# One decoder layer on eight cores: where attention, output projection and weight stores stand in the program

## The chip, the cores and the metric

The kernel runs on the 8 cores of one Trainium2 chip. Each core computes the whole layer for one of the 8 sequences of the batch, with its own copies of all weights in HBM; no core sends anything to another. The metric is the device time of the slowest core in microseconds (us). Engine names: PE is TensorE (PEld its weight loads), DVE is VectorE, ACT is ScalarE, POOL is GpSimd, SP is SyncE. SP and POOL compute nothing here: they issue DMAs. A name with a q behind it (SPq) is an engine's sequencer.

## What is computed

```python
def reference(x, ...):                       # x: (8, 4096, 1024) float32
    h = rms_norm(x, ffn1_norm_g)
    x = x + 0.5 * swiglu(h, ffn1_w_gate, ffn1_w_up, ffn1_w_down)   # 1024 -> 2816 -> 1024
    h = rms_norm(x, mix_norm_g)
    z_a, q, k_c, v_c, k_s, v_s, k_w, v_w, g = split(h @ w_in)
    y_a = gmlp_mixer(gelu(z_a), ...)         # u * (tril(W_s) v + b) in chunks of 128 positions
    y_b = nsa_mixer(q, ..., rel_bias)        # gated sum of three attentions, 8 heads in 2 groups
    x = x + concatenate([y_a, y_b]) @ w_out
    h = rms_norm(x, ffn2_norm_g)
    x = x + 0.5 * swiglu(h, ffn2_w_gate, ffn2_w_up, ffn2_w_down)
    return rms_norm(x, final_norm_g)
```

`nsa_mixer` takes queries in 32 chunks of 128. For a chunk it attends to compressed keys (one per 16 positions), to the 16 best of the 64-position blocks (chosen by the compressed scores), and to a window of 512 positions, each with a bias that depends on the distance alone (`rel_bias`, 32 buckets per head). A chunk below 8 has at most 16 blocks behind it, so that all of them are among its 16 best.

## The kernel before

**Tiling.** A sequence is 8 blocks of 512 tokens (`TB`); activations stand feature by feature, 128 partitions by 512 tokens. A matmul is 128x128 by 128x512. There are 16 feed-forwards, two per block: an even one (0, 2, ...) before the block's mixer, an odd one after it. Each has 22 pairs of `gate` and `up` (8 matmuls each), then 8 output tiles of `dn` (22 matmuls each).

**Order.** `plan()` writes one list of steps, and the five engine programs walk it, so the list sets the order on every engine. `merged(A, B, end)` mixes two lists by weight: B is through when A is at the share `end`. The stages, named here by block b:

- F0: the first feed-forward alone, 26 to 175 us of the profile.
- X_b: a feed-forward merged with the attention of block b. X_0 is 229 to 401 us, X_3 ends at 1548 us. Attention's list ends at 0.95 of the feed-forward; the last step is `ytr`, which turns the last chunk's result with 4 small matmuls into `yT` (L909), and ACT copies it out (`yc`, L1083).
- the turn between X_b and the next stage, written by `between(b)`: the output projection `om` (8 tiles of 8 matmuls, L921, halves k 0 to 3 reading the gMLP part of `yT` and k 4 to 7 the attention part), its addition to x on DVE (`oa`, L1343), and six tiles of the input projection of block b+1 (`pj`, L757).
- Z_b: the rest of the projection, the compression `cw` and the gMLP of block b, merged with a feed-forward (b from 1 to 6). Z_2 is 809 to 988 us.

**A norm** is 8 squares on ACT (`sq`, L967), 7 additions on DVE (`add`, L1147), one matmul with ones (`ones`, L710), Ln and Exp on ACT (L971, L975), and 8 multiplications on DVE (`hn`, L1160). The one that the next projection needs ("post") runs at the end of the feed-forward: all eight `hn` stand ahead of `om` on DVE. A second one, of x after `om` ("n3"), adds up along with `oa`; its `ones` stands behind the second `pj`.

**Weights** go through ten buffers W0 to W9 in the order of use; use i takes buffer i mod 10, and must wait until use i-10 has been consumed. The weights in HBM are float32. On the first two uses POOL loads them with a cast to bf16 (L1401); at the second SP also stores the bf16 tile in HBM (`scr_...`, L1478), and from then on SP loads that copy (L1486). So casts with stores fill X_0 (feed-forward 2) and Z_2 (feed-forward 3), casts alone F0 and Z_1. Both queues work in order: SP's store waits for the cast to land (`q.wait_ge(*landed(u))`), and each later load of SP stands behind it. A buffer that was stored is loaded again only when its store has landed.

**Tables.** In F0 the bias tables are made from `rel_bias`: eight float32 matmuls (L702), one per head, each spreads a head's 512 values over 128 partitions; ACT copies and writes each to `fsc` in HBM (256 KB), and 24 loads read them back shifted by one element per partition. POOL loads the 0/1 rows that mark a key's block (`KS<-c_erows`, two loads of 512 KB), in the order of uses right ahead of the cast for `dn` tile 4 of F0.

**Selection** for a chunk and group: DVE's `p1` and `p2` (8 small operations), PE's `nst` (L903) and ACT's `qm`.

## Time and profile before

| what | us |
|---|---|
| median of 3 runs (3204.88 to 3208.29) | 3206.26 |
| profiled execution, its own time | 3212.06 |
| span of its slowest core (8 cores: 3187.8 to 3210.5) | 3210.5 |
| PE busy | 2971.8 (93% of the span) |
| ACT busy | 1583.8 (49%) |
| DVE busy | 1417.5 (44%) |
| chain that ended last: PE / DMA / DVE / ACT | 74% / 10% / 5% / 5% |

How to read it: PE is nearly the whole chain, so time can come from PE's own work and from its idle time, stage by stage. The view by stretches gives per stage how long PE was busy, the granted clock of PE (1.00 is 2.4 GHz, 0.5 would be 1.2 GHz all through), the share of the 16 DMA engines that was taken, and what they moved. The share can go a little over 1, since packets of two queues overlap.

### The profile page before, as it was taken

Reading aid. Unit: us, or ns where it says so; the run is one execution under the profiler, and the core shown is the slowest. Engines: PE = TensorE matmul, PEld = TensorE weight load, DVE = VectorE, ACT = ScalarE, POOL = GpSimd, SP = SyncE. Lnnn points to the kernel's source line nnn. Section 1 sums busy time; section 2 is a strip of 40 time slices with the busy share of each in tenths; the row PEclk is TensorE's granted clock in tenths of the full one; section 3 lists DMA queues with packets and bytes.
Section 4 is the critical chain, followed back from the end, with each engine's and each line's share of the span. In section 5 each row is a group of like instructions: output and inputs, shape, how many; then the busy total and the mean of one; then the engine's idle time right before and its main releaser. Section 6 shows DMA issues by size and latency. Waiting matters only on the chain.

```text
span 3210.5 us, 59215 instructions; the slowest of 8 cores (3187.8 to 3210.5 us)
## 1 busy us (share of the span) xinstructions
PE 2971.8 (93%) x19322; PEld 1435.4 (45%) x19322; DVE 1417.5 (44%) x3036; ACT 1583.8 (49%) x2829; POOL 232.1 (7%) x440
## 2 busy tenths in 40 slices
PE   6979889999779999999899998999999999899997
PEld 2334334444334444445444554445544455355533
DVE  4345353555225544453535425354254442533153
ACT  2243242445214554366524775257752677578731
POOL 2221213011110100000000100001000000000000
PEclk9999999999889999999999999999999999999999
DMA  9989999547795443534354423634245332422254
GB/s 180 168 163 216 218 166 166 124 146 183 155 211 143 143 133 117 163 106 120 107 167 133 132 83 115 187 95 132 81 139 167 87 100 77 131 65 70 75 148 126
DMA packets 236434, 436.39 MB, mean 136 GB/s; under 512 B 29515, under 2 KB 52043, under 8 KB 234860
## 3 DMA queue, kind: packets, MB, share of 16 engines
q1 hardware_dynamic: 176172, 317.33, 33.4%
q0 software_dynamic: 56256, 112.05, 20.0%
q10 hardware_dynamic: 3712, 3.21, 0.4%
q8 instruction: 169, 2.77, 0.4%
...
## 4 chain that ended last, share of the span: by engine, by line
PE 74%; DMA 10%; DVE 5%; ACT 5%; issue 4%; POOL 0%; SPq 0%; DVEq 0%; ACTq 0%; POOLq 0%
PE psb L743 17%; PE psb L720 16%; PE psb L730 16%; PE psb L869 9%; PE psb L895 5%; PE psb L871 4%; PE psb L757 3%; DMA W<-wu 3%; PE psb L921 2%; DMA W<-wd 2%; DMA W<-scr_w 1%; DMA scr_wu<-W 1%; PE psb L773 1%; DMA W<-wfm 1%; DMA W<-scr_wfm 1%
## 5 line engine op out<-in xcount | busy, mean ns | idle before, releaser
L1073 ACT ACTIVATE PT<-psb 128x512 bf16<-128x512 f32 x1452 | 835.0, 598 | 474.6 <-PE psb L871 238.5
L720 PE MATMUL psb<-hF,W 128*128 128x512 bf16 x2816 | 765.5, 383 | 15.8 <-DVE hF L1160 6.1
L730 PE MATMUL psb<-hF,W 128*128 128x512 bf16 x2816 | 757.1, 382 | 14.2 <-DVE actT L1182 7.8
L743 PE MATMUL psb<-actT,W 128*128 128x512 bf16 x2816 | 716.6, 383 | 11.6 <-DMA W<-wd 11.1
L1166 DVE SCALAR_TENSOR_TENSOR th<-th,psb 128x512 f32<-128x512 f32 x352 | 241.4, 686 | 584.5 <-ACT th L982 584.1
L982 ACT ACTIVATE th<-psb 128x512 f32<-128x512 f32 x352 | 210.2, 597 | 583.0 <-PE psb L720 574.5
L869 PE MATMUL psb<-QS,KS 128*128 128x512 bf16 x1056 | 398.9, 380 | 10.5 <-ACT PT L1073 10.5
L720 PEld LDWEIGHTS psb<-hF,W 128*128 128x128 bf16 x2816 | 257.0, 98 | 281.2 <-issue 47.3
L895 PEld LDWEIGHTS psb<-Vs,PT 128*128 128x128 bf16 x4224 | 265.2, 98 | 258.7 <-issue 30.0
L730 PEld LDWEIGHTS psb<-hF,W 128*128 128x128 bf16 x2816 | 257.5, 98 | 271.2 <-issue 35.2
L743 PEld LDWEIGHTS psb<-actT,W 128*128 128x128 bf16 x2816 | 254.6, 98 | 262.0 <-issue 31.5
L1182 DVE TENSOR_TENSOR actT<-th,psb 128x512 bf16<-128x512 f32 x352 | 241.3, 686 | 204.9 <-PE psb L730 200.9
L895 PE MATMUL psb<-Vs,PT 128*128 128x65 bf16 x4224 | 300.1, 193 | 9.3 <-ACT PT L1073 6.6
L757 PE MATMUL psb<-hP,W 128*128 128x512 bf16 x768 | 201.0, 383 | 32.6 <-DMA W<-scr_wfm 19.9
L1187 DVE SCALAR_TENSOR_TENSOR xb<-psb,xb 128x512 f32<-128x512 f32 x128 | 88.2, 689 | 311.0 <-PE psb L743 310.9
...
L869 PEld LDWEIGHTS psb<-QS,KS 128*128 128x128 bf16 x1056 | 102.7, 97 | 73.2 <-issue 12.6
L967 ACT ACTIVATE hP<-xb 128x512 bf16<-128x512 f32 x128 | 77.1, 625 | 113.9 <-DVE xb L1187 113.9
L757 PEld LDWEIGHTS psb<-hP,W 128*128 128x128 bf16 x768 | 73.5, 98 | 127.9 <-issue 44.6
L921 PE MATMUL psb<-yT,W 128*128 128x512 bf16 x512 | 118.0, 393 | 3.2 <-DMA W<-wo 3.0
L967 ACT ACTIVATE hF<-xb 128x512 bf16<-128x512 f32 x128 | 74.2, 623 | 85.1 <-DVE xb L1343 84.0
L869 PE MATMUL psb<-QS,KW 128*128 128x512 bf16 x300 | 114.5, 382 | 0.7 <-ACT PT L1073 0.7
(160 smaller groups left out, 2482.2 us busy)
## 6 DMA issues: line engine op xcount, KB each, us to landing
W<-scr_wg SPq DMA_DIRECT2D x264, 256.0 KB, 2.8
W<-scr_wu SPq DMA_DIRECT2D x264, 256.0 KB, 2.9
W<-scr_wd SPq DMA_DIRECT2D x192, 256.0 KB, 2.7
W<-wg POOLq DMA_DIRECT2D x88, 256.0 KB, 11.6
W<-wu POOLq DMA_DIRECT2D x88, 256.0 KB, 11.6
...
W<-scr_wfm SPq DMA_DIRECT2D x72, 256.0 KB, 4.3
W<-wd POOLq DMA_DIRECT2D x64, 256.0 KB, 12.2
```

Source lines behind the costliest of these rows:

```text
L720: mm = pe.matmul(psb[bank_of["gate", n, f]][:, :], lhsT=wt[:, k, :], rhs=hF[:, k, :], start=k == 0, stop=k == 7)
L730: mm = pe.matmul(psb[bank_of["up", n, f]][:, :], lhsT=wt[:, k, :], rhs=hF[:, k, :], start=k == 0, stop=k == 7)
L743: mm = pe.matmul(psb[bank_of["dn", n, d]][:, :], lhsT=wt[:, f - 8 * s, :], rhs=actT[:, f, :], start=f == 0, stop=f == NF - 1)
L757: mm = pe.matmul(psb[bank_of["pj", b, j]][:, :], lhsT=wt[:, k, :], rhs=hP[:, k, :], start=k == 0, stop=k == 7)
L869: mm = pe.matmul(bank[:, :], lhsT=lhsT, rhs=rhs, start=True, stop=not tabs)
L895: mm = pe.matmul(bank[:, wid * h:wid * h + wid], lhsT=PT[t % 4][:, 128 * h:128 * h + 128], rhs=v, start=tile.first and h == 0, stop=False, ...
L921: mm = pe.matmul(psb[bank_of["om", b, d]][:, :], lhsT=wt[:, k, :], rhs=yT[:, k, :], start=k == 0, stop=k == 7)
L967: act.activation(out=norm_source(ni)[:, k, :], in_=xb[b % 3][:, k, :], func=AF.Square).then_inc(*S["sq"].up(ni, k))
L982: act.activation(out=th[i % 3][:], in_=psb[bank_of["gate", n, f]][:, :], func=AF.Tanh, scale=0.5).then_inc(*S["th"].up(n, f))
L1073: act.activation(out=PT[t % 4][:, :], in_=psb[bank_of["sc", t]][:, :], func=AF.Exp, scale=0.125).then_inc(*S["ex"].up(t))
L1166: v.scalar_tensor_tensor(out=th[i % 3][:], in0=th[i % 3][:], scalar=1.0, in1=psb[bank_of["gate", n, f]][:, :], op0=ALU.add, op1=ALU.mult). ...
L1182: v.tensor_tensor(out=actT[:, f, :], in0=th[i % 3][:], in1=psb[bank_of["up", n, f]][:, :], op=ALU.mult).then_inc(*S["act"].up(n, f))
```

## The change

- Attention's list is merged with `end` 1 instead of 0.95, and `ytr`, `yc` move out of it into `between`.
- `om` is cut into two halves. The first halves of tiles 0 to 2 stand right behind the feed-forward, then the post norm's `ones`, the first half of tile 3, `ytr`, and all the rest. The eight `hn` of the post norm now stand on DVE behind `oa` of tiles 0 to 3, two each. The tiles of `om` take PSUM banks by a fixed list, and the post norm's sum takes bank 4.
- The stores of the bf16 copies move from SP to POOL: at use i POOL waits until the cast of use i-6 has landed, issues its store, and only then the cast of use i.
- With no stores ahead of it, SP's load of block 2's x (`xb2`, 2 MB) stands right behind the stores of the token weights instead of behind four weight stores of X_0.
- The tables: one float32 matmul for all heads, one write of 16 KB, six loads in place of 24 with the same bytes; the rows are reversed (`turned`).
- `KS` is loaded in two parts: a quarter where it stood, the rest at the end of Z_1.
- For chunks below 8, DVE's selection, `nst` and `qm` are left out, and the first two loads of `selm`.

```diff
@@ -282,9 +283,6 @@
-        G.append((1, root(post)))
-        for k in range(4):
-            G.append((1, [("hn", post, 2 * k), ("hn", post, 2 * k + 1)]))
@@ -352,7 +350,7 @@
-            waiting.extend({"c": [("p1",) + u, ("p2",) + u, ("p3",) + u], "w": [("wc",) + u], "s": [("sw",) + u]}[tile.kind])
+            waiting.extend({"c": [("p1",) + u] + [("p2",) + u] * (u[0] >= 8) + [("p3",) + u], "w": [("wc",) + u], "s": [("sw",) + u]}[tile.kind])
@@ -377,6 +375,8 @@
     def mask(u):
+        if u[0] < 8:
+            return
         while any((TILES[t].c, TILES[t].g, TILES[t].kind) == (*u, "c") for t in lag):
@@ -426,9 +425,16 @@
     n3 = 4 * b + 2
-    if b >= 0:
+    if b < 0:
+        L += root(1) + scaled(1)
+    else:
...
+        L += [("om", b, d, 0) for d in range(3)] + (root(4 * b + 5) if b < 7 else [])
+        L += [("om", b, 3, 0), ("ytr", 4 * b + 3), ("yc", 4 * b + 3)]
         for d in range(8):
-            L += [("om", b, d), ("oa", b, d)] + square(n3, d)
+            L += ([("om", b, d, 0)] if d > 3 else []) + [("om", b, d, 1), ("oa", b, d)] + square(n3, d)
+            if d < 4 and b < 7:
+                L += [("hn", 4 * b + 5, 2 * d), ("hn", 4 * b + 5, 2 * d + 1)]
     if b == 7:
@@ -451,22 +457,21 @@
-    for h in range(8):
-        A[40 + 8 * h][1].append(("tab", h))
-    for i in range(24):
-        A[112 + 4 * i][1].append(("tabl", i))
+    A[64][1].append(("tab",))
+    for i in range(6):
+        A[112 + 16 * i][1].append(("tabl", i))
...
-            L += [("beside", "attention")] + merged(A, attention_groups(b), 0.95) + [("beside", "projection")]
+            L += [("beside", "attention")] + merged(A, attention_groups(b), 1) + [("beside", "projection")]
...
-    L += merged(ffn_groups(15, pre=27, post=31), [], 1)
+    L += merged(ffn_groups(15, pre=27, post=31), [], 1) + root(31) + scaled(31)
@@ -637,7 +645,8 @@
-    TABLES = [(TD, 256, 511, 128), (TS1, 384, 511, 128), ((TCn[0:16], TCn[32:48]), 353, 496, 16)]
...
+    TABLES = [(TD, 129, 1, 128), (TS1, 257, 1, 128), ((TCn[0:16], TCn[32:48]), 113, 16, 16)]
@@ -647,7 +656,8 @@
-        return [(ident[:, :], t) for t in key_tables(tile)]
+        rows = ident if tile.keys == tile.c - 4 else turned
+        return [(rows[:, :], t) for t in key_tables(tile)]
@@ -694,16 +704,14 @@
-        def tab(h):
-            if h == 0:
-                q.wait_ge(*S["csp"].all())
-                q.wait_ge(*S["memset"].at("rbx"))
-            claim(("tab", h), "Z", "tabcp", h)
-            pe.matmul(psb[bank_of["tab", h]][:, :], lhsT=rbx[:, h:h + 1].to_broadcast([33, 128]), rhs=ohs,
-                      start=True, stop=True).then_inc(*S["tabmm"].up(h))
+        def tab():
+            q.wait_ge(*S["csp"].all())
+            q.wait_ge(*S["memset"].at("rbx"))
+            claim("tab", "Z", "tabcp")
+            pe.matmul(psb[bank_of["tab"]][0:8, :], lhsT=rbx, rhs=ohs, start=True, stop=True).then_inc(*S["tabmm"].up())
...
-            claim(("ss", ni), "M" if ni % 4 == 2 else "S" if len(rings["A"]) == 2 else "A", "ln", ni)
+            claim(("ss", ni), 4 if ni % 4 == 1 and ni > 1 else "M" if ni % 4 == 2 else "S" if len(rings["A"]) == 2 else "A", "ln", ni)
@@ -852,8 +860,11 @@
-                q.wait_ge(*S["cer"].all())
-                q.wait_ge(*S["qm"].at(tile.c, g))
+                q.wait_ge(*S["cer0" if b < 2 else "cer1"].all())
+                q.wait_ge(*S["qk"].at(b, 11))
+                if tile.c >= 8:
...
+                    q.wait_ge(*S["qm"].at(tile.c, g))
@@ -910,16 +921,18 @@
-        def om(b, d):
-            claim(("om", b, d), "M", "oa", b, d)
-            q.wait_ge(*landed(("om", b, d)))
+        def om(b, d, half):
+            if half == 0:
+                claim(("om", b, d), [0, 1, 5, 6, 7, 3, 4, 2][d], "oa", b, d)
+                q.wait_ge(*landed(("om", b, d)))
+                q.wait_ge(*S["gm"].at(b, 3))
+            else:
+                q.wait_ge(*S["yc"].at(4 * b + 3))
...
-            q.wait_ge(*S["gm"].at(b, 3))
-            for k in range(8):
-                if k >= 4:
-                    q.wait_ge(*S["yc"].at(4 * b + 3))
+            for k in range(4 * half, 4 * half + 4):
...
-            mm.then_inc(*S["om"].up(b, d))
+            if half:
+                mm.then_inc(*S["om"].up(b, d))
@@ -928,18 +941,17 @@
-        def tab(h):
-            q.wait_ge(*S["tabmm"].at(h))
-            act.copy(out=xb[2][:, h, :], in_=psb[bank_of["tab", h]][:, :]).then_inc(*S["tabcp"].up(h))
-            q.wait_ge(*S["tabcp"].at(h))
-            act.dma_start(out=fsc.ap()[h], in_=xb[2][:, h, :]).then_inc(*S["fst"].dma(h))
+        def tab():
+            q.wait_ge(*S["tabmm"].at())
+            act.copy(out=xb[2][0:8, 0, :], in_=psb[bank_of["tab"]][0:8, :]).then_inc(*S["tabcp"].up())
+            q.wait_ge(*S["tabcp"].at())
+            act.dma_start(out=fsc.ap(), in_=xb[2][0:8, 0, :]).then_inc(*S["fst"].dma())
...
-            st, hh = i // 4, i % 4
-            table, off, step, np_ = TABLES[st % 3]
-            act.dma_start(out=stage[st][0:np_, 128 * hh:128 * hh + 128],
-                          in_=bass.AP(fsc, (st // 3 * 4 + hh) * 65536 + off, [[step, np_], [1, 128]])).then_inc(*S["tabld"].dma(st, hh))
+            table, off, step, np_ = TABLES[i % 3]
+            act.dma_start(out=stage[i][0:np_, :].rearrange("p (h q) -> p h q", h=4),
+                          in_=bass.AP(fsc, i // 3 * 4 * 512 + off, [[step, np_], [512, 4], [1, 128]])).then_inc(*S["tabld"].dma(i))
@@ -1273,6 +1285,8 @@
+            if c < 8:
+                return
@@ -1360,9 +1376,11 @@
-        def block_rows():
+        def block_rows(part):
...
+            ks = slice(2 * TB, T) if part else slice(0, 2 * TB)
             for g in range(2):
-                p.dma_start(out=KS[g][64 * (1 - g):64 * (1 - g) + 64, :], in_=dr["c_erows"]).then_inc(*S["cer"].dma(g))
+                p.dma_start(out=KS[g][64 * (1 - g):64 * (1 - g) + 64, ks], in_=dr["c_erows"][:, ks]).then_inc(*S["cer%d" % part].dma(g))
@@ -1384,11 +1402,17 @@
             if u == ("dn", 0, 4, 0):
-                block_rows()
+                block_rows(0)
+            if u == ("gate", 4, 4):
+                block_rows(1)
             if u == ("pj", 0, 7):
...
                 store_and_load(0)
+            if i >= 6 and USES[i - 6] in BY_CAST and is_stored(USES[i - 6]):
+                q.wait_ge(*landed(USES[i - 6]))
+                src, dst = weight(USES[i - 6], scr)
+                p.dma_start(out=src, in_=dst).then_inc(*S["Wst%d" % ((i - 6) % NW)].dma(i - 6))
             if u not in BY_CAST:
@@ -1443,7 +1467,6 @@
-            load_block_constants(0)
@@ -1469,13 +1492,9 @@
-            if u[0] == "pj" and u[1] and u[2] == 8:
+            if u[0] == "pj" and u[1] >= 2 and u[2] == 8:
...
-                if is_stored(u):
-                    src, dst = weight(u, scr)
-                    q.wait_ge(*landed(u))
-                    sp.dma_start(out=src, in_=dst).then_inc(*S["Wst%d" % (i % NW)].dma(i))
```

On SP in Z_2, at the first loads of `cw` (scr_w1) and around them. W0 to W9 are the buffers, `scr_wg2` and `scr_wu2` the stored copies of feed-forward 3's gate and up. Before:

```order
L1478 DMA scr_wg2<-W6 128x1024
L1478 DMA scr_wu2<-W7 128x1024
L1478 DMA scr_wg2<-W8 128x1024
L1478 DMA scr_wu2<-W9 128x1024
L1486 DMA W0<-scr_w1 128x1024
L1478 DMA scr_wg2<-W1 128x1024
L1486 DMA W2<-scr_w1 128x1024
L1478 DMA scr_wu2<-W3 128x1024
L1478 DMA scr_wg2<-W4 128x1024
L1486 DMA W5<-scr_w1 128x1024
```

and now:

```order
L1505 DMA W5<-scr_wfm 128x1024
L1505 DMA W2<-scr_wfm 128x1024
L1505 DMA W0<-scr_w1 128x1024
L1505 DMA W2<-scr_w1 128x1024
L1505 DMA W5<-scr_w1 128x1024
L1505 DMA W7<-scr_w1 128x1024
L1505 DMA W0<-scr_wfm 128x1024
```

The loads of `cw` and `pj` follow each other on SP, and the stores have gone to POOL, where they stand between casts.

On PE at the end of X_3 (L743 is `dn`, L869 attention scores, L895 their weighting of values, L909 `ytr`, L710 `ones`, L921 `om`, L757 `pj`). Before:

```order
L895 MATMUL psb<-Vs,PT 128x65 x8
L743 MATMUL psb<-actT,W 128x512 x2
L909 MATMUL psb<-ident,ybb 128x128 x4
L743 MATMUL psb<-actT,W 128x512 x22
L710 MATMUL psb<-hP,onesm 128x512
L921 MATMUL psb<-yT,W 128x512 x64
L757 MATMUL psb<-hP,W 128x512 x16
L710 MATMUL psb<-hF,onesm 128x512
```

and now (the same operations are L751, L880, L906, L920, L718, L933 and L765):

```order
L906 MATMUL psb<-Vs,PT 128x65 x8
L751 MATMUL psb<-actT,W 128x512 x2
L906 MATMUL psb<-Vs,PT 128x65 x4
L933 MATMUL psb<-yT,W 128x512 x12
L718 MATMUL psb<-hP,onesm 128x512
L933 MATMUL psb<-yT,W 128x512 x4
L920 MATMUL psb<-ident,ybb 128x128 x4
L933 MATMUL psb<-yT,W 128x512 x48
L765 MATMUL psb<-hP,W 128x512 x16
L718 MATMUL psb<-hF,onesm 128x512
```

`ytr` has moved from ahead of the last 22 `dn` matmuls to behind 16 of `om`, and `ones` from ahead of `om` to behind 12 of it.

On DVE at the same place (L1338 ends the last chunk, L1147 is `add`, L1160 `hn`, L1343 `oa`). Before:

```order
L1187 SCALAR_TENSOR_TENSOR xb<-psb,xb 128x512
L1147 TENSOR_TENSOR rstd<-rstd,hP 128x512
L1147 TENSOR_TENSOR hP<-rstd,hP 128x512
L1160 SCALAR_TENSOR_TENSOR hP<-xb,g_mix_norm_g,rstd 128x512 x8
L1343 TENSOR_TENSOR xb<-psb,xb 128x512 x3
L1147 TENSOR_TENSOR rstd<-hF 128x512
```

and now (`oa` is L1358, `hn` L1172, `add` L1159):

```order
L1353 TENSOR_TENSOR ybb<-yb,vtmp 128x256
L1159 TENSOR_TENSOR hP<-rstd,hP 128x512
L1358 TENSOR_TENSOR xb<-psb,xb 128x512
L1172 SCALAR_TENSOR_TENSOR hP<-xb,g_mix_norm_g,rstd 128x512 x2
L1358 TENSOR_TENSOR xb<-psb,xb 128x512
L1172 SCALAR_TENSOR_TENSOR hP<-xb,g_mix_norm_g,rstd 128x512 x2
L1358 TENSOR_TENSOR xb<-psb,xb 128x512
L1159 TENSOR_TENSOR rstd<-hF 128x512
```

The first `oa` stands ahead of the first `hn`, and the last additions of the last chunk ahead of the norm's last `add`.

## Rows read from the trace of the kernel before

**Rows 1.** Who waited for whom, PE, whole span: us, times, longest.

```profile
PE psb L710 <- DVE hP L1147: 25.8, 11, 4.1
PE psb L816 <- DMA W<-scr_w: 23.9, 7, 8.8
PE psb L757 <- DMA W<-scr_wfm: 19.9, 3, 10.0
PE psb L869 <- ACT PT L1073: 11.2, 8, 2.0
PE psb L903 <- DVE NS L1293: 6.0, 3, 3.2
```

**Rows 2.** Stretches: length, PE, PEld, DVE, ACT, POOL busy; PEclk, DMA share, GB/s.

```profile
315.00:401.00 86.00, 75.70 (x433) 34.28 (x431) 32.64 (x84) 24.72 (x42) 19.56 (x37) 0.99 1.07 217
809.00:900.00 91.00, 72.26 (x343) 32.11 (x344) 25.81 (x39) 17.50 (x33) 16.92 (x32) 0.91 0.83 176
900.00:988.00 88.00, 69.14 (x340) 29.52 (x339) 28.74 (x47) 14.48 (x25) 14.80 (x28) 0.86 1.00 222
```

**Rows 3.** Timeline of PE in F0: start, us, line, operation, count, idle before.

```profile
52.25 1.12 PE L702 MATMUL psb<-hP 33*128 33x512 f32 x2
53.31 1.47 PE L720 MATMUL psb<-hF,W 128*128 128x512 bf16 x6
...
146.75 21.11 PE L743 MATMUL psb<-actT,W 128*128 128x512 bf16 x88 [5.94 <-DMA W<-wd]
```

**Rows 4.** DMA issues, whole span: count, KB each, median us to landing.

```profile
fsc<-xb ACTq DMA_DIRECT2D x8, 256.0 KB, 7.7
...
KS<-c_erows POOLq DMA_DIRECT2D x2, 512.0 KB, 16.4
```

**Rows 5.** Timeline of SP in X_0: the load of block 2's x.

```profile
236.05 4.96 SPq L1419 DMA_DIRECT2D xb<-xT  x8
...
242.82 5.28 SPq L1478 DMA_DIRECT2D scr_wg<-W  x1
```

**Rows 6.** DMA queues, 275 to 395 us (in X_0): packets, MB, share of 16 engines.

```profile
q0 software_dynamic: 7239, 12.66, 74.3%
q1 hardware_dynamic: 7184, 12.69, 31.7%
```

**Rows 7.** Timeline of SP in Z_2: a store, then the first `cw` load.

```profile
834.40 0.32 SPq L1478 DMA_DIRECT2D scr_wu<-W  x1
834.88 0.66 SPq L1486 DMA_DIRECT2D W<-scr_w  x1
```

**Rows 8.** Timeline of PE there.

```profile
844.29 0.59 PE L816 MATMUL psb<-csrc,W 128*128 128x64 bf16 x8 [8.81 <-DMA W<-scr_w]
```

**Rows 9.** Timeline of POOL in Z_2: a cast, and the wait ahead of it.

```profile
820.48 0.53 POOL L1401 DMA_DIRECT2D W<-wu  x1 [8.04 <-PE psb L757]
```

**Rows 10.** Timeline of PE at the turn behind X_3.

```profile
1543.19 0.38 PE L909 MATMUL psb<-ident,ybb 128*128 128x128 bf16 x4 [1.40 <-DVE ybb L1338]
1543.42 4.91 PE L743 MATMUL psb<-actT,W 128*128 128x512 bf16 x22
1551.14 0.38 PE L710 MATMUL psb<-hP,onesm 128*128 128x512 bf16 x1 [2.81 <-DVE hP L1147]
1551.57 13.97 PE L921 MATMUL psb<-yT,W 128*128 128x512 bf16 x64
1565.38 3.62 PE L757 MATMUL psb<-hP,W 128*128 128x512 bf16 x16
1569.49 0.38 PE L710 MATMUL psb<-hF,onesm 128*128 128x512 bf16 x1 [0.50 <-DVE hF L1147]
```

**Rows 11.** Timeline of ACT there: table load for Ln, then Exp.

```profile
1551.60 1.28 ACT L971 ACT_TABLE_LOAD   x1 [1.75 <-PE psb L710]
...
1553.58 0.63 ACT L975 ACTIVATE rstd<-rstd 128x512 f32<-128x512 f32 x1
```

**Rows 12.** Timeline of DVE there.

```profile
1541.47 0.18 DVE L1328 RECIPROCAL small<-psb 128x4 f32<-128x4 f32 x1 [5.42 <-PE psb L895]
...
1548.44 0.69 DVE L1187 SCALAR_TENSOR_TENSOR xb<-psb,xb 128x512 f32<-128x512 f32 x1 [4.19 <-PE psb L743]
...
1554.33 5.39 DVE L1160 SCALAR_TENSOR_TENSOR hP<-xb,g_mix_norm_g,rstd 128x512 bf16<-128x512 f32 x8 [3.33 <-ACT rstd L975]
1559.63 1.88 DVE L1343 TENSOR_TENSOR xb<-psb,xb 128x512 f32<-128x512 f32 x3
...
1568.66 0.69 DVE L1147 TENSOR_TENSOR hF<-rstd,hF 128x512 bf16<-128x512 f32 x1 [0.23 <-ACT hF L967]
```

More of the change, by code:

```diff
@@ L403, in attention_groups @@
     settle()
-    G.append((0.5, [("ytr", 4 * b + 3), ("yc", 4 * b + 3)]))
     return G
@@ L479 @@
         USES.append(_s[0:3])
-    elif _s[0] in ("om", "cw"):
+    elif _s[0] == "om" and _s[3] == 0:
+        USES.append(_s[0:3])
+    elif _s[0] == "cw":
         USES.append(_s)
@@ L597, in build @@
     sqb = PT[0:2]
-    stage = [xb[2][:, i, :] for i in range(6)]
+    stage = [xb[2][:, 1 + i, :] for i in range(6)]
     S = {nm: Ev(es.enter_context(nc.semaphore("s_" + nm))) for nm in COMPUTE}
```

16 lines of the change are left out of this document (10 added, 6 removed).

## Prediction

> **What bounds the kernel now.** I read the table of busy times first: PE is busy for 93% of the span and carries 74% of the chain that ended last. So only two things can shorten the run: less work on PE, or less time in which PE stands or runs at its lower clock. Next come the waits of PE over the whole span [rows 1]: the largest are for the sum of the post norm (L710), for two kinds of loads of stored weights (L816 is `cw`, L757 `pj`), for the exponentials of ACT (L869) and for the selection (L903). Then the view by stretches [rows 2], to see which stage has which limit. In X_0 the DMA engines are taken to 1.07 and move 217 GB/s, while PE's clock is 0.99: the weights set the pace there. In Z_2 they are at 0.83 and 1.00, and PE's granted clock falls to 0.91 and 0.86, so that in part of the stage PE is at 1.2 instead of 2.4 GHz, after it has stood. In the later stages, which load stored weights only, the limit is PE itself, and its idle time sits at the turns. The timelines [rows 3, 5, 7 to 12] show the single waits. So I cost the change in four places: F0, X_0, Z_2 and the turns.
>
> **F0.** The first pair of table matmuls starts at 52.25 us and the next `gate` matmul at 53.31 [rows 3]: 1.06 us each time. Seven of eight pairs go: -7.4 us of PE's own work. The weights must keep up for that to count: the same change takes 8 x 256 KB of writes to `fsc` away [rows 4], 2.1 MB. Then PE stands 5.94 us for `wd` at 146.75 us, right behind the two loads of `KS`, which took 16.4 us to land [rows 3, 4]. The 88 matmuls after it take 21.1 us; at 13.81 us for 64 (from 1551.57 to 1565.38) [rows 10], 0.216 us each, they would take 19.0, so 2.1 us more go to the clock. Of these 8 us I give the quarter that is still loaded there 2 us: -6. Sum for F0 -13 us. Bounds: -15 if both go in full; -8 if the casts only keep up with half of the matmuls saved and the quarter still costs 4 us. I take the end near -15, since the time of these waits follows the bytes in the way.
>
> **X_0.** PE waits 6.0 us for the selection, three times [rows 1]. That goes, but I cost it at nothing: the casts cover it, since with the DMA engines at 1.07 PE would only come earlier to weights that have not landed. If that cover is gone it is worth -6. What counts is what leaves the queue of transfers: the load of block 2's x, 8 x 256 KB or 2.1 MB, issued at 236.05 us [rows 5], which also holds up the stores behind it (the issue of one takes 5.28 us). Now it stands ahead of the stage. At 217 GB/s [rows 2] it takes 9.7 us of DMA time; I give half of that back, as the stage before is itself short of DMA time at its end (an estimate): -5 us. Against it: casts and stores now share one queue. Their shares, 74.3% and 31.7% [rows 6], add up to 106%, so a little of them overlaps now; if nothing does, the stage of 172 us is 6% longer, +10. Bounds -12 (with part of the 6.0) and +10.
>
> **Z_2.** At 844.29 us PE has stood 8.81 us for a `cw` load [rows 8]. SP issued that load at 834.88, straight behind a store at 834.40 [rows 7] which had waited for its cast. In the new order SP has loads alone, so this wait goes, and with it nearly all of 23.9 + 19.9 = 43.8 us [rows 1]. But that is no gain of 43.8: the same bytes have to come. In 179 us the stage moved 176 x 91 + 222 x 88 us, 35.6 MB [rows 2]; at 217 to 222 GB/s that needs 160 to 164 us. So 15 to 19 us is the most. POOL also stands until 820.48 us for a buffer that PE still holds with a `pj` weight [rows 9], 11 us into the stage, and the order of uses leaves that as it is; now the stores behind that wait stand with it. That takes about half: -9 us, between 0 and -19.
>
> Here the Trainium skill speaks against the change: "DMA: Bandwidth & Descriptors", section "Issuing engines are not separate DMA queues", says that transfers issued by different engines run on the same 16 DMA engines, and that the choice of the issuer saves only its own issuing time. By that rule X_0 and Z_2 gain nothing from the new issuer; by the rows, a load that waits behind a store that waits for a cast loses 8.81 us of PE without a DMA engine at fault, so the order within a queue does count. The sum by the rule is the first rival.
>
> **The turns.** Here the chain has to be followed. Time 0 is the end of `dn` (at X_3 1548.16 us, 0.28 before `dr` starts on DVE at 1548.44) [rows 12]. Before: PE stands 1.40 us for `ytr` ahead of it, 2.81 us for the post norm's `ones`, 0.50 us for the `ones` of n3 at 1569.49 [rows 10]: 4.7 us a turn, and n3's `ones` is 21.3 us behind time 0, 23.0 with `ytr` and its wait. Now: 12 matmuls of `om` cover 2.6 us. DVE does `dr` and an `add` (to 1.5), then the last chunk, which took from 1541.47 on 1.5 us [rows 12], and then the norm's last `add`, to 3.65. So `ones` starts at 3.8, not 2.7: 1.1 us of wait. ACT loads its table 0.46 us later and is through with Ln and Exp 3.05 us after `ones` started [rows 10, 11], at 6.85; `yc` stands behind them and ends at 7.4. PE has done the half tile and `ytr` by 5.1 and stands 2.3 us for `yc`. The first `oa` starts at 8.6, and all eight `hn` stand behind it, although their input is ready at 6.9. DVE needs 0.60 us for each `oa` and `add` and 0.67 for each `hn` (1.88 for three, 5.39 for eight, back to back) [rows 12]: four `oa`, two `add` and eight `hn` end at 17.6, four more `oa` and five `add` (with a 0.23 us wait) at 23.4. n3's `ones` follows at 23.6, against 23.0 before. So PE's waits change place, and DVE's chain is later by 0.6 us: seven turns +4. The last turn has no post norm and gains about 1.4 us from `ytr`. I take +2 in all; bounds -33 (all three waits gone seven times) and +14 (2 us a turn, if PE falls to 1.2 GHz after its second wait more often than now, or the first `pj` waits for a bank that a late `oa` holds).
>
> **The rest.** Attention at 1 instead of 0.95 is 5% thinner: of 11.2 us of waits for exponentials [rows 1] I take 1 off, between 0 and -5. 164 more issues of 0.53 us [rows 9] on POOL fill waiting time there. Six table loads carry the bytes of 24. The rest of `KS` loads at the end of Z_1, where PE has weights waiting. All at nothing; if PE's cover fails at one of them it is 1 to 2 us.
>
> **Sum.** -13 - 5 - 9 + 2 - 1 = -26 us. Against the profiled execution's own 3212.1 that is 3186; this execution is 5.8 above the median of 3206.3, so I predict 3180.
>
> **Rivals.**
> 1. The weights' stages stay as long as they are: DMA engines at 1.0 move the same bytes in the same time, and the waits of PE in Z_2 only become waits for casts. Then -13 + 2 - 1: 3194. For it: the shares of [rows 2]; against it: 0.83 in the first half of Z_2.
> 2. The turns close: if the sum of the post norm and `yc` come in time, 4.7 us of seven turns go, 33 us in place of +2: 3145. For it: 12 matmuls do cover most of 2.81 us. Against it: DVE's chain, and `yc` behind Ln and Exp.
> 3. Slower: the one queue runs dry. POOL now waits for the landing of use i-6 ahead of every cast, at most six casts are under way, and a store stands behind the casts issued before it. 12.66 MB in 120 us [rows 6] are 48 pairs, 2.5 us each. If a pair of cast and store takes 0.4 us more, 136 pairs cost 54 us: 3206 - 12 + 54 = 3248. It decides from 0.09 us a pair on. Against it: all ten buffers stay in the circle of cast and store, so the queue always holds some. The Trainium skill, same page, section "SWDGE vs HWDGE vs iDMA", says that transfers of GpSimd and of SP feed different queues inside a DMA engine, which takes turns between them; by that rule a store loses its turn of its own, and this rival gains a little.
>
> **How the numbers follow.** Forecast 0.60, rival 1 0.22, rival 2 0.08, rival 3 0.10. A change of 0.2% (6.4 us) is about what a measurement of this kernel can tell from none. The forecast's bounds in the three large terms give 3160 to 3192; with rival 1 and some of the bad ends of X_0 and the turns the range is 3158 to 3200, leaving rivals 2 and 3 out. Faster: 0.58 + 0.19 + 0.08 = 0.85; within 0.2%: 0.07; slower: 0.08, nearly all of it rival 3.
>
> **What would show it.** F0: one pair at L702's new line, no wait of several us for `wd`, `dn` done near 155 us. X_0: a wait for the selection is gone and waits for W have come; the stage lasts 160 to 170 us. Z_2: no waits for scr_w and scr_wfm, small ones for W<-wu, wg, wd; the stage lasts near 170 us. Turns: waits for hP near 1 us, new ones of 2 us for yT at `om`, and n3's `ones` no earlier than now. I am wrong if the DMA engines' GB/s falls in X_0 (rival 3), or if the turns have no wait for yT (rival 2).

## The result, and the profile after

The changed kernel takes 3190.26 us (median of three runs), the kernel before 3206.26 (of three) in the same session: a ratio of 0.9949, with a 95% interval from 0.9926 to 0.9972, 16 us faster. Some executions run at a lower granted clock on four cores or all eight and take longer, and all times and ratios here leave those out (with them, the medians of five are 3191.39 and 3208.29). The forecast was 3180, with a range from 3158 to 3200. Run again beside the experiments, the same kernel gave 0.9928 [0.9906, 0.9950], 23 us faster. So the sign and 16 to 23 of the 26 us came; where they came from is another matter.

The profiled execution of the changed kernel took 3190.26 us, its span is 3188.7 on core 3. PE is still busy for 93% and carries 71% of the chain that ended last (74% before); transfers now carry 15% (10% before), and the stores of weights that the page lists in that chain went from 1% (`scr_wu`) to 8% (`scr_wu` 3, `scr_wd` 2, `scr_wg` 2, `scr_w` 1). PE's waits over the whole span, the answer to [rows 1]:

```profile
PE psb L751 <- DMA W<-wd: 26.2, 31, 3.6
PE psb L728 <- DMA W<-wg: 19.1, 16, 2.8
PE psb L933 <- ACT yT L1095: 12.0, 8, 2.2
...
PE psb L824 <- DMA W<-scr_w: 8.4, 3, 5.3
PE psb L933 <- DMA W<-wo: 7.9, 3, 5.5
PE psb L738 <- DMA W<-wu: 7.1, 11, 1.2
```

The wait for stored `wfm` is gone, that for stored `w1` (scr_w) fell from 23.9 to 8.4 us, that for the selection is gone. In their place stand waits for casts: wd was at 11.1 us before, wo at 3.0, wg at 2.3, and wu not among the listed ones. In Z_2 alone the exchange is nearly even. PE's waits for weights there, before (809 to 988 us):

```profile
PE psb L757 <- DMA W<-scr_wfm: 19.9, 3, 10.0
PE psb L816 <- DMA W<-scr_w: 17.6, 4, 8.8
```

and after (802 to 978 us):

```profile
PE psb L728 <- DMA W<-wg: 15.9, 11, 2.8
PE psb L751 <- DMA W<-wd: 14.9, 15, 3.6
PE psb L738 <- DMA W<-wu: 5.2, 7, 1.2
```

37.5 us of waits for stored weights have become 36.0 us of waits for casts. Of the 23.9 us for `w1` before, 6.2 lay in Z_1; of the 8.4 us after, 8.2 do. Lines have moved: `gate` is L728, `up` L738, `dn` L751, `ones` L718, `pj` L765, `cw` L824, `ytr` L920, `om` L933.

The stretches that answer to [rows 2] (X_0's later half, and the halves of Z_2):

```profile
300.00:382.00 82.00, 73.85 (x419) 32.57 (x418) 24.82 (x56) 22.07 (x38) 36.94 (x70) 1.00 1.05 212
802.00:890.00 88.00, 71.05 (x337) 30.00 (x338) 25.45 (x38) 17.56 (x33) 31.98 (x60) 0.98 0.90 182
890.00:978.00 88.00, 68.30 (x345) 27.97 (x344) 29.21 (x48) 14.49 (x25) 34.52 (x65) 0.96 1.03 218
```

PE's granted clock in Z_2 rose from 0.91 and 0.86 to 0.98 and 0.96; its longest wait for a weight there is now 3.6 us and was 10.0. But the transfers move what they moved: 212 GB/s in X_0 (217 before), 182 and 218 in Z_2 (176 and 222). The DMA queues of X_0, 220 to 383 us, show it (packets, MB, share of 16 engines):

```profile
q0 software_dynamic: 14932, 34.23, 104.7%
```

In [rows 6] two queues, with 74.3% and 31.7%, moved 25.35 MB in 120 us, 211 GB/s. Now one queue holds casts and stores and moves 34.23 MB in 163 us, 210 GB/s. Its share reads 104.7% all by itself, so a share over 1 does not need two queues whose packets overlap, which the text ahead of the prediction gave as the reason.

F0, on PE's timeline:

```profile
60.19 1.02 PE L711 MATMUL psb<-hP 33*8 33x512 f32 x2
...
140.33 14.40 PE L751 MATMUL psb<-actT,W 128*128 128x512 bf16 x66 [0.24 <-DMA W<-wd]
```

One table pair, no long wait for `wd`, and `dn` is through at 154.7 us; before it was 167.9 [rows 3]. The eight cores of one execution differ in the stages with casts, so stage lengths below are medians of the eight: F0's `dn` ends at 155.1 us after and at 166.0 before.

The turn behind X_3 on PE, the answer to [rows 10]:

```profile
1531.52 2.87 PE L933 MATMUL psb<-yT,W 128*128 128x512 bf16 x12
1535.08 0.38 PE L718 MATMUL psb<-hP,onesm 128*128 128x512 bf16 x1 [0.69 <-DVE hP L1159]
...
1538.77 12.21 PE L933 MATMUL psb<-yT,W 128*128 128x512 bf16 x48 [2.04 <-ACT yT L1095]
...
1555.37 0.38 PE L718 MATMUL psb<-hF,onesm 128*128 128x512 bf16 x1 [0.94 <-DVE hF L1159]
```

and on DVE the last `dr`, the first `oa` and n3's last `add`:

```profile
1531.55 0.69 DVE L1199 SCALAR_TENSOR_TENSOR xb<-psb,xb 128x512 f32<-128x512 f32 x1 [5.73 <-PE psb L751]
...
1540.51 0.69 DVE L1358 TENSOR_TENSOR xb<-psb,xb 128x512 f32<-128x512 f32 x1 [5.58 <-PE psb L933]
...
1554.53 0.69 DVE L1159 TENSOR_TENSOR hF<-rstd,hF 128x512 bf16<-128x512 f32 x1 [0.23 <-ACT hF L979]
```

With time 0 at 1531.27 (0.28 before `dr`), `ones` starts at 3.8 (forecast 3.8), PE waits 2.0 us for `yT` (2.3), the first `oa` starts at 9.2 (8.6), n3's `ones` at 24.1 (23.6).

Where the stages without casts begin, the time can be read in two pieces. X_2's first `gate` matmul on the core shown, before (core 7):

```profile
988.36 0.59 PE L720 MATMUL psb<-hF,W 128*128 128x512 bf16 x2
```

and after (core 3):

```profile
978.47 0.59 PE L728 MATMUL psb<-hF,W 128*128 128x512 bf16 x2
```

From there to the end 3210.5 - 988.4 = 2222.1 us before and 3188.7 - 978.5 = 2210.2 after: 12 us of the 22 between these two spans lie behind X_2's start, where I had put about nothing (medians of the eight cores: 2220.2 and 2210.6, 10 us). PE's waits in that piece, up to the last block's turn, before:

```profile
PE psb L710 <- DVE hP L1147: 13.4, 6, 2.8
PE psb L869 <- ACT PT L1073: 10.2, 7, 2.0
PE psb L909 <- DVE ybb L1338: 10.1, 6, 1.8
PE psb L895 <- ACT PT L1073: 7.2, 18, 1.1
PE psb L730 <- DVE th L1166: 4.5, 4, 1.4
...
PE psb L730 <- DVE actT L1182: 4.4, 10, 0.8
PE psb L710 <- DVE hF L1147: 3.6, 3, 2.5
```

and after:

```profile
PE psb L933 <- ACT yT L1095: 8.9, 6, 2.2
PE psb L906 <- ACT PT L1085: 8.9, 21, 1.1
PE psb L718 <- DVE hF L1159: 7.8, 4, 2.5
...
PE psb L880 <- DVE VCF L1278: 3.7, 1, 3.7
...
PE psb L718 <- DVE hP L1159: 2.9, 6, 0.7
PE psb L765 <- DVE xb L1358: 2.7, 2, 2.3
PE psb L920 <- ACT rstd L983: 2.7, 2, 1.3
...
PE psb L880 <- ACT PT L1085: 2.3, 2, 2.0
...
PE psb L738 <- DVE th L1178: 2.0, 2, 1.2
...
PE psb L738 <- DVE actT L1194: 1.0, 3, 0.5
```

The waits of the turns (hP, hF, ybb before; yT, hF, hP, xb, rstd after) went from 27.1 to 25.0 us. The waits beside attention (exponentials, `up` behind th and actT) went from 26.3 to 14.2, less 3.7 for one new wait for VCF: with the turns 10.5 of the 12 us.

### The profile page after: what moved, and what is told of

The parts are those of the page before. It is cut to its first block, busy times and chain, and to the rows that moved or that the text cites. A ratio compares the mean times of both kernels' runs of the same rounds, so it can differ in the third digit from the quotient of the medians.

```text
span 3188.7 us, 58746 instructions; the slowest of 8 cores (3144.0 to 3188.7 us)
## 1 busy us (share of the span) xinstructions
PE 2961.1 (93%) x19292; PEld 1429.3 (45%) x19292; DVE 1386.1 (43%) x2892; ACT 1570.7 (49%) x2806; POOL 323.0 (10%) x607
## 4 chain that ended last, share of the span: by engine, by line
PE 71%; DMA 15%; ACT 5%; DVE 4%; issue 4%; POOL 1%; SPq 0%; DVEq 0%; ACTq 0%; POOLq 0%
PE psb L751 16%; PE psb L728 16%; PE psb L738 15%; PE psb L880 9%; PE psb L906 6%; PE psb L882 4%; DMA scr_wu<-W 3%; DMA scr_wd<-W 2%; PE psb L765 2%; DMA scr_wg<-W 2%; PE psb L933 1%; DMA W<-wd 1%; DMA W<-w 1%; DMA W<-wg 1%; DMA scr_w<-W 1%
## 5 line engine op out<-in xcount | busy, mean ns | idle before, releaser
L728 PE MATMUL psb<-hF,W 128*128 128x512 bf16 x2816 | 759.5, 382 | 34.1 <-DMA W<-wg 19.1
L738 PE MATMUL psb<-hF,W 128*128 128x512 bf16 x2816 | 753.6, 380 | 11.7 <-DMA W<-wu 7.1
L751 PE MATMUL psb<-actT,W 128*128 128x512 bf16 x2816 | 724.0, 381 | 27.1 <-DMA W<-wd 26.2
L880 PE MATMUL psb<-QS,KS 128*128 128x512 bf16 x1056 | 399.6, 380 | 4.2 <-ACT PT L1085 2.7
L728 PEld LDWEIGHTS psb<-hF,W 128*128 128x128 bf16 x2816 | 256.4, 98 | 299.3 <-issue 64.9
L906 PEld LDWEIGHTS psb<-Vs,PT 128*128 128x128 bf16 x4224 | 266.1, 98 | 262.9 <-issue 31.6
L738 PEld LDWEIGHTS psb<-hF,W 128*128 128x128 bf16 x2816 | 256.3, 98 | 267.6 <-issue 29.3
L751 PEld LDWEIGHTS psb<-actT,W 128*128 128x128 bf16 x2816 | 250.6, 98 | 272.4 <-issue 48.8
L906 PE MATMUL psb<-Vs,PT 128*128 128x65 bf16 x4224 | 300.5, 193 | 11.2 <-ACT PT L1085 8.5
L765 PE MATMUL psb<-hP,W 128*128 128x512 bf16 x768 | 202.1, 384 | 15.2 <-DVE xb L1358 4.1
L933 PE MATMUL psb<-yT,W 128*128 128x512 bf16 x512 | 123.7, 399 | 20.3 <-ACT yT L1095 12.0
L880 PEld LDWEIGHTS psb<-QS,KS 128*128 128x128 bf16 x1056 | 102.8, 97 | 66.4 <-issue 6.0
L765 PEld LDWEIGHTS psb<-hP,W 128*128 128x128 bf16 x768 | 73.9, 98 | 112.3 <-issue 30.6
L880 PE MATMUL psb<-QS,KW 128*128 128x512 bf16 x300 | 114.2, 381 | 0.8 <-DVE VCF L1278 0.5
## 6 DMA issues: line engine op xcount, KB each, us to landing
W<-wd POOLq DMA_DIRECT2D x64, 256.0 KB, 10.9
```

The lines of the kernel that those rows point to most:

```text
L728: mm = pe.matmul(psb[bank_of["gate", n, f]][:, :], lhsT=wt[:, k, :], rhs=hF[:, k, :], start=k == 0, stop=k == 7)
L738: mm = pe.matmul(psb[bank_of["up", n, f]][:, :], lhsT=wt[:, k, :], rhs=hF[:, k, :], start=k == 0, stop=k == 7)
L751: mm = pe.matmul(psb[bank_of["dn", n, d]][:, :], lhsT=wt[:, f - 8 * s, :], rhs=actT[:, f, :], start=f == 0, stop=f == NF - 1)
L765: mm = pe.matmul(psb[bank_of["pj", b, j]][:, :], lhsT=wt[:, k, :], rhs=hP[:, k, :], start=k == 0, stop=k == 7)
L880: mm = pe.matmul(bank[:, :], lhsT=lhsT, rhs=rhs, start=True, stop=not tabs)
L906: mm = pe.matmul(bank[:, wid * h:wid * h + wid], lhsT=PT[t % 4][:, 128 * h:128 * h + 128], rhs=v, start=tile.first and h == 0, stop=False, ...
```

## Experiments

All ratios are to the kernel before, in the same session.

**The parts alone.** Each is the kernel before with one group of edits. First F0:

```diff
-    for h in range(8):
-        A[40 + 8 * h][1].append(("tab", h))
+    A[64][1].append(("tab",))
...
-                block_rows()
+                block_rows(0)
+            if u == ("gate", 4, 4):
+                block_rows(1)
```

> The kernel before with only the change's edits in F0: one pair of table matmuls instead of eight, six table loads, and KS loaded in two parts. Theory of the prediction: F0 is 12 to 13 us shorter (148.7 to about 136 us) and all of it stays, since every stage up to Z_2 is short of transfers: the run is 11 to 13 us faster than the kernel before. Rival (given back): the casts keep their pace and only PE comes earlier, so the stages up to the end of Z_2 are longer by half of it: 4 to 7 us faster.

Measured 0.9976 [0.9954, 0.9999]: 8 us faster, with an interval from 0 to 15. The forecast's 13 lies in it, half of it too. F0's `dn` ends at 153.9 us here, and at 161.7 and 162.0 in the next two kernels, which ran in the same session without these edits: 8 us as well.

Then the stores:

```diff
+            if i >= 6 and USES[i - 6] in BY_CAST and is_stored(USES[i - 6]):
+                q.wait_ge(*landed(USES[i - 6]))
...
-                    q.wait_ge(*landed(u))
-                    sp.dma_start(out=src, in_=dst).then_inc(*S["Wst%d" % (i % NW)].dma(i))
```

> The kernel before with one edit: the stores of the cast weights are issued by POOL, six uses behind the cast, and no longer by SP. The load of block 2's x comes early with it, since SP no longer waits. Prediction: X_0 5 us and Z_2 9 us shorter, together 14 us faster. Theory formed on the traces of the two kernels (bytes): the DMA engines are at a share of about 1 in X_0 and Z_2 either way, the waits of PE only change from loads to casts, and the x load takes from Z_0 what X_0 gains: between 4 us faster and 3 us slower. Rival (one queue): stores and casts now queue behind one another, the engines move less, over 6 us slower.

Measured 0.9984 [0.9958, 1.0011]: 5 us faster, not told apart from none; 14 lies just outside the interval (-13 to +4). So do the 6 us of loss expected if the one queue ran dry.

Then the turn, with attention to the feed-forward's end:

```diff
-    G.append((0.5, [("ytr", 4 * b + 3), ("yc", 4 * b + 3)]))
...
+        L += [("om", b, d, 0) for d in range(3)] + (root(4 * b + 5) if b < 7 else [])
+        L += [("om", b, 3, 0), ("ytr", 4 * b + 3), ("yc", 4 * b + 3)]
...
-merged(A, attention_groups(b), 0.95)
+merged(A, attention_groups(b), 1)
```

> The kernel before with only the turn's edits: attention merged to the end of the feed-forward, om in two halves, ytr and yc behind the norm's ones, hn between the oa. Prediction: +0.6 us a turn, +2 us in all, less 1 for the thinner attention: 1 us slower, within noise. Theory from the stage lengths of the two traces (X_b and B_b of blocks 1 to 7 together 14 us shorter, 6.5 of it in block 6): about 10 to 14 us faster. Rival 2 of the prediction (the turns close): 33 us faster.

Measured 0.9966 [0.9942, 0.9989]: 11 us faster, the largest of the three by its middle value. The piece behind X_2's start is as long as in the changed kernel, 3188.0 - 977.95 = 2210.1 us on the core shown (medians 2210.0 and 2210.6; before 2220.2):

```profile
977.95 0.59 PE L725 MATMUL psb<-hF,W 128*128 128x512 bf16 x2
```

This profile starts X_2 10 us earlier than that of the kernel before too, though its edits hardly touch the stages ahead of X_2: between two executions these stages differ by that much. The selection left out for chunks below 8 was not run by itself.

**Parts undone.** The changed kernel again, then with the stores back on SP, then with attention ending at 0.95:

> The changed kernel once more, on the chip of the next three, so that they can be compared with it: 0.995 of the kernel before, as in the result, and the same stage lengths from X_2 on within 1 us; the stages with casts may differ by some us.

Measured 0.9928 [0.9906, 0.9950].

```diff
-            if i >= 6 and USES[i - 6] in BY_CAST and is_stored(USES[i - 6]):
...
+                    q.wait_ge(*landed(u))
+                    sp.dma_start(out=src, in_=dst).then_inc(*S["Wst%d" % (i % NW)].dma(i))
```

> The changed kernel with the stores of the cast weights back on SP's queue, behind each landing; all else as changed. Prediction: the move was worth X_0 5 and Z_2 9 us, so this is 14 us slower than the changed kernel. Theory from the single parts (F0's edits alone were worth 8 us, the stores alone 5, the turn alone 11, the whole change 16): the first two share the same DMA time, so this is 0 to 5 us slower than the changed kernel, with waits of 8 us for stored w1 and wfm back in Z_2.

Measured 0.9927 [0.9907, 0.9948], not told apart from the kernel with the move (to some 10 us). PE's waits for weights in this kernel:

```profile
PE psb L824 <- DMA W<-scr_w: 21.2, 7, 7.2
...
PE psb L765 <- DMA W<-scr_wfm: 16.3, 3, 9.3
PE psb L728 <- DMA W<-wg: 9.6, 6, 3.8
PE psb L751 <- DMA W<-wd: 8.2, 13, 2.1
```

The old waits are back, 37.5 us of them, and no cost shows: wd, wg, wu and wo stand at 60.3 us in the changed kernel and at 22.9 here (wo 3.8, wu 1.3), so that with w1 and wfm the sums are 71.0 there (wfm's casts 2.3) and 60.4 here. The waits change their name, and no gain shows. But the stages do not stay as they are. The table has their lengths in us, medians of the eight cores. X_0 goes from its first `gate` to its last `dn`, Z_1 and Z_2 go from their first `gate` to the first `gate` of X_1 and X_2, and the other two rows are what lies between. The first two columns differ by the issuer of the stores alone, and so do the last two, but these were profiled in different sessions.

| stage | changed kernel, second run (POOL) | this one (SP) | stores alone (POOL) | kernel before (SP) |
|---|---|---|---|---|
| end of F0 to X_0 | 65.4 | 59.9 | 64.4 | 60.6 |
| X_0 | 156.7 | 160.9 | 159.9 | 166.0 |
| end of X_0 to Z_1 | 55.0 | 48.3 | 45.7 | 49.0 |
| Z_1 | 141.4 | 133.6 | 139.4 | 138.9 |
| Z_2 | 168.7 | 172.9 | 165.4 | 173.8 |

With the stores on POOL, X_0 and Z_2 are 4 to 8 us shorter in both pairs, near the 5 and 9 forecast. The way from F0 to X_0 is 4 to 6 us longer in both, and in the changed kernel the turn behind X_0 and Z_1 are 7 and 8 us longer. In that turn PE waits for casts of wo (7.9 us in the result's profile, 3.8 here), in Z_1 for stored w1 (8.2 and 4.1 us). So what X_0 and Z_2 gain is given back beside them. These are single executions, and the cores of one differ by 5 to 11 us in Z_1.

```diff
-merged(A, attention_groups(b), 1)
+merged(A, attention_groups(b), 0.95)
```

> The changed kernel with one number back: attention is merged with the feed-forward up to 0.95 of it, as before, not to its end. Prediction: the thinner attention was worth 1 us (0 to 5), so this is 1 us slower. Theory from the two traces (PE's waits beside attention in X_1 to X_7 are 15 us less after the change, while the turns' own waits are 3 us more): these 15 us hang on this number, and 10 to 15 us come back. Rival: they went because ytr left the attention stretch, and 0 to 3 us come back.

Measured 0.9950 [0.9931, 0.9970], 7 us slower than the changed kernel in the same session, with intervals that overlap. From X_2's start on it takes 3179.8 - 961.0 = 2218.8 us, 8.6 more than the changed kernel on the cores shown. The median of the eight cores is 2217.7, against 2210.2 to 2212.2 in the six executions that have the changed kernel's order there, 5.5 to 7.5 more:

```profile
961.00 0.59 PE L728 MATMUL psb<-hF,W 128*128 128x512 bf16 x2
```

So this one number carries most of what was gained behind X_2's start (by these medians 8 to 10 us from 2220.2), if not the 10 to 15 expected. The rest, 2.5 us, goes with the other edits; that it is `ytr` and the norm's `ones` having left the attention stretch was not shown by a run of its own.

**What sets the stages with casts.** F0's gain could be PE's matmuls or the 2.1 MB of writes that went with them. This puts the bytes back, and no work on PE:

```diff
+            for k in range(8):
+                act.dma_start(out=extra.ap()[k], in_=dr["xT"][128 * k:128 * k + 128, 0:TB]).then_inc(*S["fst"].dma(k))
```

> The changed kernel with 2.1 MB more to transfer in F0 and nothing more on PE: ACT issues eight copies of 256 KB of x into a scratch tensor that nobody reads, where the kernel before wrote its eight tables. Prediction: F0's gain was 7.4 us of PE's own matmuls and 6 us of the rows of KS, so these bytes are hidden or cost 2 us. Theory formed on the parts (F0's edits alone are worth 8 us, and adding the stores' move to them nothing): the stages with casts are as long as their bytes, 2.1 MB at 210 GB/s are 10 us: 8 to 12 us slower than the changed kernel.

Measured 0.9965 [0.9949, 0.9980]: 5 us above the first run of the changed kernel, 12 above the second. F0's `dn` ended at 170.2 us (168.0 to 172.6 on the eight cores), against medians of 153.2 to 156.5 in the ten other profiled executions with F0's edits, and 166.0 in the kernel before: with the bytes back F0 is longer than it was with eight pairs of matmuls. The bytes are not hidden. But the run is not as clean as it was meant to be: these copies read HBM too, where the old writes came from SBUF, the table loads wait for all of them, and ACT stood 8.83 us behind them (its timeline):

```profile
96.91 0.60 ACT L997 ACTIVATE th<-psb 128x512 f32<-128x512 f32 x1 [8.83 <-DMA extra<-xT]
```

PE shows 4.1 us of that as a wait for th. So of the 14 to 17 us in F0 10 to 13 are left for the bytes (an estimate: 2.1 MB at the 162 GB/s that this run moved in F0 are 13 us), and of the run's 5 to 12 us 1 to 8. How much of F0's gain was PE's own stays open.

The load of block 2's x, held until X_0 runs:

```diff
             if u == ("gate", 2, 2):
                 q.wait_ge(*S["tabs"].all())
+                q.wait_ge(*S["gate"].at(2, 2))
```

> The changed kernel with one more wait: SP issues the load of block 2's x only when PE has done the third gate tile of X_0, about where it stood before the change. Prediction: the early load is worth 5 us in X_0, so this is 5 us slower than the changed kernel, and Z_0 stays. Theory (bytes): Z_0, which has become 4 to 7 us longer, is short by what X_0 gets, so Z_0 falls from 25 to about 21 us, X_0 with B_0 grows by 4 to 8, and the run is the same within 3 us.

Measured 0.9946 [0.9925, 0.9967]. SP issued the load at 230.39 us here, at 169.32 in the changed kernel, and neither of that kernel's two ratios (0.9949, 0.9928) lies outside the interval. From F0's last `dn` to X_0's first `gate` it took 60.3 us instead of 65.3 and 65.4 (first and second run of the changed kernel), and from there to Z_1's first `gate` 218.9 instead of 216.3 and 211.0 (medians of the eight cores). What one stage gets the next one pays, as the theory had it.

Twelve buffers:

```diff
-NW = 10
+NW = 12
```

> The changed kernel with twelve buffers for weights instead of ten. Theory (bytes: the DMA engines are at a share of 1.0 in X_0 and Z_2, so it does not matter how early a cast is issued): within 3 us of the changed kernel, the waits for W<-wg, wu and wd stay near 50 us. Rival (the circle of a buffer: cast 10 us, 2 us to the store, store 11 us, so ten buffers give one weight in 2.5 us, and the order in POOL's queue holds casts back): two more buffers shorten X_0 and Z_2 by up to a sixth of their waits, 5 to 15 us faster than the changed kernel.

Measured 0.9893 [0.9876, 0.9911]: below the result's interval, 18 us by the ratios against the first run of the changed kernel and 11 against the second (whose interval it overlaps by 0.0005). Against the kernel with the late load of x, which is as fast as the changed kernel and ran in the same session, it is 17 us faster, and the intervals lie apart. Z_1 is 8 us and Z_2 4 us shorter than in the changed kernel's second run (133.1 and 164.4 us, medians of the cores). Z_1 took 133.6 with ten buffers and the stores on SP: the two buffers give back there about what the stores on POOL had cost. So the rival has something to it, and "the stages are as long as their bytes" is too simple. PE's waits for weights in this kernel:

```profile
PE psb L751 <- DMA W<-wd: 24.5, 24, 3.5
PE psb L728 <- DMA W<-wg: 12.1, 14, 2.2
```

The waits for stored w1, 8.4 us in the changed kernel and nearly all of it in Z_1, are gone. In the changed kernel POOL and with it the stores also stand in Z_2 behind a buffer that PE still holds with a `pj` weight, as in [rows 9]: 7.50 us ahead of a cast at 813.72. With twelve buffers this wait is still there (7.88 us at 806.49), so it is not this wait that the buffers took away. Which wait made Z_2 shorter was not tried.

**A better turn.** The last turn of y ahead of the norm's `ones`:

```diff
-        L += [("om", b, d, 0) for d in range(3)] + (root(4 * b + 5) if b < 7 else [])
-        L += [("om", b, 3, 0), ("ytr", 4 * b + 3), ("yc", 4 * b + 3)]
+        L += [("om", b, d, 0) for d in range(4)] + [("ytr", 4 * b + 3), ("yc", 4 * b + 3)]
+        L += root(4 * b + 5) if b < 7 else []
```

> The changed kernel with one order turned round: the last turn of y (ytr on PE, yc on ACT) stands behind four half tiles of om and ahead of the norm's ones, Ln and Exp. Theory (the turn is a chain on DVE that starts with the first oa, and yc behind Ln and Exp sets that start): yc ends 3 us earlier, PE's wait for yT at om (12.0 us in 8 waits) goes, the first oa starts at 5 to 5.5 instead of 8.6 us after the end of dn, n3's ones comes at about 20.5 instead of 23.9: 3 us in each of seven turns, 20 us faster than the changed kernel. Rival: the eight hn wait for Exp anyway and set n3's ones; the wait for yT only moves to hP: 0 to 4 us faster.

Measured 0.9936 [0.9910, 0.9962], as the changed kernel; behind X_2's start it is 2 to 4 us shorter (medians of the eight cores 2208.3, and 2210.6 and 2212.2). The wait for `yT` shrank as meant, and came back behind `om` (the turn behind X_2 on PE):

```profile
1164.99 10.52 PE L933 MATMUL psb<-yT,W 128*128 128x512 bf16 x48 [0.61 <-ACT yT L1095]
...
1180.43 3.48 PE L765 MATMUL psb<-hP,W 128*128 128x512 bf16 x8 [3.20 <-DVE xb L1358]
```

The second `pj` takes the bank of `om`'s last tile, and waits for the last `oa` that reads it. So I gave `om` and the last `ytr` other banks, put the first half of one more tile of `om` behind the norm's `ones`, and moved n3's `ones` behind the third `pj`:

```diff
-claim(("om", b, d), [0, 1, 5, 6, 7, 3, 4, 2][d], "oa", b, d)
+claim(("om", b, d), [0, 1, 2, 5, 6, 7, 3, 4][d], "oa", b, d)
...
-        if b >= 0 and i == 1:
+        if b >= 0 and i == 2:
```

> The changed kernel with the last turn of y ahead of the norm's ones, and three more edits where the first try showed the next wait: ytr has bank 3, om's tiles stand in banks 0, 1, 2, 5, 6, 7, 3, 4, so that the first projections take banks whose oa come first (the second pj had waited 3.20 us for the last oa), and the ones of n3 follow the third projection instead of the second. Theory (the turn is bound by DVE's chain from the first oa to n3's last add, about 21.5 us behind the end of dn, and PE can be covered until then by a third pj): PE's waits in a turn fall from 6.5 us to about 2.5, 7 turns: 25 us faster than the changed kernel. Rival: the hn of n3 or the next projections' norms come later by what ones comes later, and give it back: within 6 us of the changed kernel.

Measured 0.9982 [0.9964, 1.0001]: 11 to 17 us slower than the changed kernel (17 against its run in the same session, and there the intervals lie apart). In the turn behind X_2, PE now stands at the head-norm matmul (L773) that follows the second `pj`:

```profile
1176.43 0.38 PE L773 MATMUL psb<-PT,bdm 128*128 128x512 bf16 x1 [3.20 <-ACT PT L1017]
```

It waits for ACT's square of the projection (L1017), and on ACT that stands behind n3's last square, which waits for the last `oa`:

```profile
1175.17 0.63 ACT L979 ACTIVATE hF<-xb 128x512 bf16<-128x512 f32 x1 [0.57 <-DVE xb L1358]
1175.71 1.06 ACT L1017 ACTIVATE PT<-psb 128x512 bf16<-128x512 f32 x2
```

Both tries end at DVE's chain of `oa`, `add` and `hn`, which in both turns runs from the first `hn` to the last `oa` with no gap that the timeline shows. Why the second is slower than the first as a whole was not traced.

Last, the first edit of the turn with twelve buffers:

> The changed kernel with both edits that seemed to help: the last turn of y ahead of the norm's ones, as in a_yc, and twelve buffers for weights, as in a_nw12. Theory (the two act in different stages: the buffers in Z_1 and Z_2, the order in the turns of X_2 to X_6, where it shortened what follows X_2's start by 3 us): 0.988 of the kernel before, 3 us faster than a_nw12 alone, and faster than both kernels. Rival (the order gains nothing outside noise, or the earlier weights of the next stage are given back): 0.989 to 0.991.

Measured 0.9918 [0.9886, 0.9949]: faster than the kernel before, and not told apart from twelve buffers alone or from the changed kernel. Twelve buffers alone has the lowest ratio of all versions.

## Why the prediction was right or wrong

The total lies in the range with the sign forecast, but two terms of the sum missed, in opposite directions. (The range's upper end was also drawn too low: with the bounds as given, the bad ends of the three large terms add up to 3209, not 3192. The measured time is under both.)

- **F0, -13.** In the profiled core `dn` ends 13.1 us earlier (10.9 by the medians of the eight cores), and the three signs (one pair, no wait for `wd`, `dn` done near 155 us) are there. Within one session it ends 8 us earlier, and by the ratio of F0 alone it is worth 8 us of the run, the lower of the two bounds. How I shared it out is not shown: I gave 7.4 us to PE's matmuls and no price to the 2.1 MB beside them, and with such bytes put back, and no matmul, F0 is 14 to 17 us longer, 4 of them by a wait on ACT.
- **X_0, -5, and Z_2, -9: the step that failed.** The waits came as I said: that for the selection went, those for wfm and w1 went from Z_2, small ones for casts came. (The 43.8 us that I took for Z_2 were of the whole span; 6.2 of them lay in Z_1.) The two stages are shorter with the stores on POOL, X_0 by 4 to 6 us and Z_2 by 4 to 8, and they last 160.2 and 169.3 us in the result's profile (medians), where I had 160 to 170 and near 170. The step from there to the run's time did not hold: I added both gains to the sum and set no price on the stages beside them, but for half of the load of x. With the stores on POOL the way from F0 to X_0, the turn behind X_0 and Z_1 are 5.5, 6.7 and 7.8 us longer in the changed kernel, and with the stores back on SP it is as fast (0.9927 against 0.9928, where 14 us would be 0.0044). Inside Z_2, 36.0 us of waits for casts took the place of 37.5. Rival 1, which had 0.22, has the run's time right for these terms, but not its reason, that the stages stay as long as they are. By the Trainium skill, "DMA: Bandwidth & Descriptors", section "Issuing engines are not separate DMA queues", transfers of all issuers run on the same 16 DMA engines, and starting them on several engines saves only the time to issue them. The pair 0.9927 and 0.9928 agrees; the stage lengths moved all the same.
- **The turns, +2.** The chain was followed rightly: every time in it came within 0.7 us. The sum was off a little: the turns' waits from X_2 on fell by 2.1 us, where I had them grow, and with attention back at 0.95 the piece behind X_2's start is still 2.5 us shorter than before (2217.7 and 2220.2, medians).
- **Attention at 1 instead of 0.95, -1 (between 0 and -5): mis-sized.** Undone, it costs 5.5 to 7.5 us behind X_2's start by the medians (8.6 on the cores shown) and 7 us of the run. I looked at one line of waits, 11.2 us for the scores (L869), and took a share of it. With 0.95 back, the waits from X_2 on are longer by 1.9 us for the scores, 1.6 for the values (L906) and 2.1 for `up` behind actT: three lines, over the six stages X_2 to X_7, of which I had costed one.
- **The rest, nothing.** The further issues on POOL showed no cost of their own. The thinner selection seems to have gained something outside X_0: X_1, which has chunks 4 to 7 and no casts, takes from its first `gate` to its last `dn` 177.3 us before, 177.1 with F0's edits alone, 177.4 with the stores alone, 174.2 with the turn alone and 170.7 in the changed kernel (the eight cores of each agree within 0.1). The 3.5 us that no part gives point to the selection, the one edit there without a run of its own; that the parts act on each other is not excluded.
- **Rivals 2 and 3** did not come: the waits for `yT` are there, and one queue moves 210 GB/s where two moved 211; the +10 that I allowed for two queues no longer overlapping had no ground, as one queue alone reads 104.7%.

So -13, -5, -9, +2, -1 became about -8, between -5 and 0 together for the next two, and -11 for the last two. That the time comes within 10 us of the forecast is in part luck: two misses cancel, the 14 us of which little or nothing came and some 10 that I had not seen.
